# A decoder step's feed-forward: the first four hidden chunks of each layer by plain products

**Profile.** How to read it: one execution, slowest core, us unless ns; L and a number is a source line. 1 busy time by engine, 2 the same in 40 slices (tenths; PEclk the granted TensorE clock), 3 DMA queues, 4 the chain that set the end, 5 groups by cost and what they waited for, 6 DMA issues and landing times.

```text
span 1564.9 us, 30168 instructions
## 1 busy us (share of the span) xinstructions
PE 1443.4 (92%) x11504; PEld 1356.2 (87%) x11504; DVE 1019.7 (65%) x1861; ACT 778.1 (50%) x1413; POOL 597.9 (38%) x528
## 2 busy tenths in 40 slices
PE   7999988976799999999899998999678999999978
PEld 6999964876799999998899696779678999999978
DVE  4044555457778788885551796753777888888654
ACT  4242754335545454543563456752455555454344
POOL 4664863251232332320346585415232232332113
PEclk9999987988999999999999999999789999999999
DMA  5322443330233333321234222213112323233122
GB/s 168 92 96 78 157 147 98 115 91 24 68 95 109 95 108 95 108 81 55 74 102 123 83 82 80 63 58 131 54 55 83 106 95 109 95 109 109 43 66 96
DMA packets 59166, 144.59 MB, mean 92 GB/s; under 512 B 5481, under 2 KB 20357, under 8 KB 58518
## 3 DMA queue, kind: packets, MB, share of 16 engines
q1 hardware_dynamic: 56614, 134.04, 27.6%
q10 hardware_dynamic: 2416, 8.72, 1.5%
HBM read 135.97 MB, written 6.76 MB: 91 GB/s over the span
## 4 chain that ended last, share of the span: by engine, by line
PE 77%; DVE 11%; ACT 4%; issue 3%; DMA 2%; POOL 2%; SPq 1%; DVEq 0%; ACTq 0%; POOLq 0%
PE PS L1134 27%; PE PS L932 24%; PE PS L1153 15%; PE PS L970 1%; DVE v_sum L2315 1%; PE PS L1055 1%; PE PS L1033 1%; PE PS L1201 1%; DMA kcA<-in_cache_k 1%; DVE sqsum L2226 1%; PE PS L1042 1%; ACT act_hi L1641 1%; DVE xn L2330 1%; DVE x L2415 1%; PE PS L1480 1%
## 5 line engine op out<-in xcount | busy, mean ns | idle before, releaser
L779 POOL TENSOR_TENSOR v_lo<-v_raw,v_hi 128x512 fp32r<-128x512 f32 x132 | 208.2, 1589 | 534.2 <-ACT v_hi L1788 534.2
L702 POOL TENSOR_TENSOR w_lo<-w_raw,w_hi 128x512 fp32r<-128x512 f32 x156 | 209.0, 1361 | 360.7 <-ACT w_hi L1630 352.0
L932 PE MATMUL PS<-act_hi,w_hi 128*128 128x260 f32 x1088 | 313.7, 288 | 0.6 <-DVE act_lo L2696 0.5
L932 PE MATMUL PS<-act_lo,w_hi 128*128 128x260 f32 x1088 | 307.2, 282 | 0.0
L932 PE MATMUL PS<-act_hi,w_lo 128*128 128x260 f32 x1088 | 307.0, 282 | 0.0
L1630 ACT ACTIVATE w_hi<-w_raw 128x1024 fp32r<-128x1024 f32 x122 | 128.5, 1054 | 240.2 <-PE PS L932 208.1
L1134 PE MATMUL PS<-act_hi,v_hi 128*128 128x260 f32 x704 | 205.1, 291 | 14.4 <-ACT pp L1762 8.9
L932 PEld LDWEIGHTS PS<-act_hi,w_hi 128*128 128x128 f32 x1088 | 204.7, 188 | 15.2 <-issue 13.0
L1153 PE MATMUL PS<-h_hi,w_hi 128*128 128x260 f32 x704 | 199.3, 283 | 14.0 <-DVE x L2415 14.0
L932 PEld LDWEIGHTS PS<-act_lo,w_hi 128*128 128x128 f32 x1088 | 204.8, 188 | 0.3
L932 PEld LDWEIGHTS PS<-act_hi,w_lo 128*128 128x128 f32 x1088 | 204.9, 188 | 0.0
(11 more groups left out here) (387 smaller groups left out, 3353.4 us busy)
## 6 DMA issues: line engine op xcount, KB each, us to landing
w_raw<-in_w SPq DMA_DIRECT2D x122, 512.0 KB, 3.8
v_raw<-in_w SPq DMA_DIRECT2D x88, 512.0 KB, 3.6
kcA<-in_cache_k SPq DMA_DIRECT2D x8, 512.0 KB, 6.7
biasC<-scratch_rows SPq DMA_DIRECT2D x12, 256.0 KB
vcA<-in_cache_v SPq DMA_DIRECT2D x4, 512.0 KB, 5.4
kcC<-in_pool_k SPq DMA_DIRECT2D x16, 128.0 KB, 2.7
vcC<-in_pool_v SPq DMA_DIRECT2D x16, 128.0 KB, 2.6
out_y<-x SPq DMA_DIRECT2D x7, 260.0 KB, 4.4
```

The costliest lines, as they stand in the source:

```text
L702: ins = pool.tensor_tensor(out[at], t[at], u[at], op)
L779: pool.tensor_tensor(v_lo[:, k, :], v_raw[:, place, at:at + DM // 2], v_hi[:, k, :].bitcast(F32), ALU.subtract).then_inc(S("up_pool"), 1)
L932: mm = pe.matmul(PS[:, 2 * place + half, 0:HALF], w[:, s, j * P:(j + 1) * P], r[:, c, cols], start=first and n == 0 and i == 0, stop=last ...
```

**Timings so far.**

| | us |
|---|---|
| time, median of 3 runs | 1563.86 (1562.88 to 1564.11) |
| the profiled execution's own time | 1566.72 |
| its span | 1564.9 |
| PE busy | 1443.4 (92%) |
| DVE busy | 1019.7 (65%) |
| ACT busy | 778.1 (50%) |
| POOL busy | 597.9 (38%) |
| chain that ended last, PE share | 77% |

**Reference program.**

```python
def ffn_ple(x, p_l, l, prm):                 # D_MODEL = 1024, D_FF = 2816
    hn = rmsnorm(x, prm['g_ffn'][l])
    x = x + (jax.nn.silu(hn @ prm['w_ff1'][l]) * (hn @ prm['w_ff3'][l])) @ prm['w_ff2'][l]
    u = rmsnorm(x, prm['g_ple'][l])
    return x + jax.nn.sigmoid(u @ prm['w_ple_gate'][l]) * (p_l @ prm['w_ple_proj'][l])
```

**Patch.**

`FS = 4`. Hidden chunks 0 to 3 of each layer are computed by plain products: for each chunk a gate block and a value block of 1024 by 128 weights, in the two weight slots that the output blocks use, against the whole normalized activation (96 matmuls a chunk where the block products have 84). The normalized chunks are split as wholes (act_hi, act_lo). T1 to T4 and the seven weight operands of chunk 4 are built while the plain chunks run. The block products, and with them the down steps, begin with chunk 4. The first plain block goes chunk by chunk; the last two run their second half first, since T1's parts overwrite part of the activation.

```diff
+FS = 4
+UP = 2 * FS
...
 # TensorE
+                def gate_and_value(f):
+                    for u in range(2):
+                        b = L["up"] + 2 * f + u
+                        if f:
+                            pe.wait_ge(S("up_dve"), count_of(UP_DVE, l, "ah"[u], f - 1))
+                        if f == 0 and u == 0:
+                            by_chunk(b, b % 2, 2, range(KC), arrived=act_chunk(3 * l + 1))
+                        elif f < FS - 1:
+                            block_products(b, b % 2, 2 + u, EVERY, act_hi, act_lo)
+                        else:
+                            second_half_first(b, 2 + u)
...
-                for f in range(FC):
+                for f in range(FS):
+                    gate_and_value(f)
+                for f in range(FS, FC):
                     g, m = f // DG - 1, 2 * (f % DG)
                     product("P1", f)
-                    if f:
+                    if f > FS:
                         product("P4", f - 1)
...
 # GpSimd
-                blocks(L["out"] + KC // 2, 2)
+                blocks(L["out"] + KC // 2, KC // 2 + UP - 2)
+                low(L["down"] - 2, (L["down"] - 2) % 2)
                 for k in MAIN:
-                    up_low(l, 0, k)
-                blocks(L["out"] + KC // 2 + 2, 2)
+                    up_low(l, FS, k)
+                low(L["down"] - 1, (L["down"] - 1) % 2)
...
 # ScalarE
-                act.wait_ge(S("w_used"), L["out"] + 1)
-                for k in MAIN + SUMS:
-                    up_high(0, k)
...
+                high(L["up"], L["up"] % 2)
                 act.wait_ge(S("w_used"), L["proj"])
...
+                for o in range(4, KC):
+                    project(o)
+                    normal_high(o - 4)
+                high(L["up"] + 1, (L["up"] + 1) % 2)
+                for c in range(4, KC):
+                    normal_high(c)
+                for f in range(FS):
+                    b = L["up"] + 2 * f + 2
+                    high(b, b % 2)
+                    gated(f)
+                    if f == FS - 3:
+                        for name in ("T2", "T3", "T4"):
+                            moving_high(name, 0)
+                            moving_high(name, 2)
+                    elif f == FS - 2:
+                        for k in MAIN + SUMS:
+                            up_high(FS, k)
+                    elif f == FS - 1:
+                        moving_high("T1", 0)
+                        moving_high("T1", 2)
+                    if f < FS - 1:
+                        high(b + 1, (b + 1) % 2)
+                    h_high(f)
...
 # VectorE
-                for k in SUMS:
-                    up_sum(0, k)
-                for k in SUMS:
-                    up_low(0, k)
                 add_squares(3 * l + 1, KC - 1)
...
+                normalized(0)
+                for c in range(1, KC):
                     normalized(c)
...
+                    normal_low(c - 1)
+                normal_low(KC - 1)
+                for i in (1, 2):
+                    for c in (0, 2):
+                        moving_sum(i, c)
+                for f in range(FS):
+                    if f == FS - 1:
+                        for k in SUMS:
+                            up_low(FS, k)
+                    gated(f)
+                    if f == 0:
+                        for i in (3, 4):
+                            for c in (0, 2):
+                                moving_sum(i, c)
+                    elif f == FS - 2:
+                        for k in SUMS:
+                            up_sum(FS, k)
+                    elif f == FS - 1:
+                        block_low(L["down"])
+                        moving_low("T1", 0)
+                        moving_low("T1", 2)
+                    h_of(f)
+                    h_low(f)
+                    if f == FS - 3:
+                        for name in ("T2", "T3", "T4"):
+                            moving_low(name, 0)
+                            moving_low(name, 2)
```

More of the change, by code:

```diff
@@ L41 @@
 B_PR0 = B_OUT0 + KC
-B_D0 = B_PR0 + 2
+B_UP0 = B_PR0 + 2
+B_D0 = B_UP0 + UP
 B_G0 = B_D0 + DN
@@ L46 @@
 B_PR1 = B_OUT1 + KC
-B_D1 = B_PR1 + 2
+B_UP1 = B_PR1 + 2
+B_D1 = B_UP1 + UP
 B_G1 = B_D1 + DN
@@ L120, in build @@
         t4_lo = sb("t4_lo", [P, 4, HALF], F32R, scope=sR)
+        sR.close()
+        sR = ExitStack()
+        t4_sum = sb("t4_sum", [P, 4, HALF], scope=sR)
         sR.close()
@@ L258, in build @@
         t_hi = sb("t_hi", [P, 3, 4, HALF], F32R)
+        sT = ExitStack()
+        t23_sum = sb("t23_sum", [P, 2, 4, HALF], scope=sT)
+        sT.close()
         t_lo = sb("t_lo", [P, 2, 4, HALF], F32R)
@@ L314, in build @@
         BX, BY, BZ = 0, 1, 2
-        UP_ORDER = []
-        for f in range(FC):
-            UP_ORDER += [("P1", f)] + ([("P4", f - 1)] if f else []) + [(n, f) for n in ("P5", "P2", "P6", "P3", "P7")]
-        UP_ORDER.append(("P4", FC - 1))
         MAIN = (V_A11, V_A12, V_A22)
         SUMS = (V_S1, V_S2, V_S4, V_S3)
[L325 to L333, removed]
-            more = f + 1 < FC
-            if f:
-                UP_ACT += [("high", V_S3, f), ("p1", f)]
-                UP_DVE += [("c22", f - 1), ("low", V_S3, f), ("c21", f - 1), ("h", f - 1), ("p15", f)]
+        UP_ORDER = [("B12", 0)]
+        for f in range(FS, FC):
+            UP_ORDER += [("P1", f)] + ([("P4", f - 1)] if f > FS else []) + [(n, f) for n in ("P5", "P2", "P6", "P3", "P7")]
+        UP_ORDER.append(("P4", FC - 1))
+        UP_POOL = [("low", k, FS) for k in MAIN]
+        UP_ACT = [("pp", o) for o in range(KC)]
+        UP_DVE = [("xn", c) for c in range(KC)] + [("t", 1, 0), ("t", 1, 2), ("t", 2, 0), ("t", 2, 2)]
+        for f in range(FS):
+            UP_ACT += [("e", f, i) for i in range(3)]
+            UP_DVE += [("low", k, FS) for k in SUMS] if f == FS - 1 else []
+            UP_DVE += [("a", f)]
+            if f == 0:
+                UP_DVE += [("t", 3, 0), ("t", 3, 2), ("t", 4, 0), ("t", 4, 2)]
+            if f == FS - 2:
+                UP_ACT += [("high", k, FS) for k in MAIN + SUMS]
+                UP_DVE += [("sum", k, FS) for k in SUMS]
+            UP_ACT += [("h_high", f)]
+            UP_DVE += [("h", f), ("h_low", f)]
+        for f in range(FS, FC):
+            more = f + 1 < FC
+            if f > FS:
+                UP_ACT += [("high", V_S3, f)]
+                UP_DVE += [("c22", f - 1), ("low", V_S3, f), ("c21", f - 1), ("h", f - 1)]
+            UP_ACT += [("p1", f)]
+            UP_DVE += [("p15", f)]
             if more:
@@ L341, in build @@
                 UP_DVE += [("sum", V_S1, f + 1)]
-            if f:
+            if f > FS:
                 UP_ACT += [("high", V_A22, f), ("h_high", f - 1)]
                 UP_POOL += [("low", V_A22, f)]
-                UP_DVE += [("h_low", f - 1), ("u2", f)]
+                UP_DVE += [("h_low", f - 1)]
+            UP_DVE += [("u2", f)]
             if more:
@@ L437, in build @@
         LAYERS = (
-            dict(out=B_OUT0, down=B_D0, proj=B_PR0, gate=B_G0, w_up=W_UP0, w_down=W_DN0, w_proj=W_PR0, w_gate=W_G0),
-            dict(out=B_OUT1, down=B_D1, proj=B_PR1, gate=B_G1, w_up=W_UP1, w_down=W_DN1, w_proj=W_PR1, w_gate=W_G1),
+            dict(out=B_OUT0, up=B_UP0, down=B_D0, proj=B_PR0, gate=B_G0, w_up=W_UP0, w_down=W_DN0, w_proj=W_PR0, w_gate=W_G0),
+            dict(out=B_OUT1, up=B_UP1, down=B_D1, proj=B_PR1, gate=B_G1, w_up=W_UP1, w_down=W_DN1, w_proj=W_PR1, w_gate=W_G1),
         )
@@ L443, in build @@
         FREE_V = 8 + D_ALL + 8
-        NORMED = (0, 8, 22, 30, 38, 52)
+        NORMED = (0, 8, 24, 32, 40, 56)
         IN = (
@@ L560, in layer_weights @@
                 L = LAYERS[l]
-                weights(L["out"] + 2, L["out"] + 4, 46 * l)
+                weights(L["out"] + 2, L["proj"], (W_OUT1 - B_OUT1) * l)
+                weights(L["proj"], L["up"], L["w_proj"] - L["proj"])
+                weights(L["up"], L["up"] + 4, L["w_up"] - L["up"])
                 for name, n in ((("kv_out", 32), ("s_out", 16)) if l == 0 else (("kv_out", 80),)):
                     sp.wait_ge(S(name), n)
-                sp.wait_ge(S("w_used"), L["out"] + 1)
-                for n in range(3):
+                for n in range(UP, UP + 3):
                     up_block(l, n)
[L567 to L572, removed]
+                weights(L["up"] + 4, L["down"], L["w_up"] - L["up"])
+                down_weights(l, 0)
+                up_block(l, UP + 3)
+                down_weights(l, 1)
+                for f in range(FS, FC):
                     if f + 2 < FC:
                         up_block(l, 2 * f + 4)
-                    if 4 <= f and f - 2 < DN:
+                    if f - 2 < DN:
                         down_weights(l, f - 2)
@@ L773, in up_low @@
             def up_low(l, f, k):
-                n = 2 * f + (k == V_A22)
-                place = (2 * FC * l + n) % 3
+                place = (2 * (FC - FS) * l + 2 * (f - FS) + (k == V_A22)) % 3
```

(155 more changed lines are left out.)

31 lines of the change are left out of this document (12 added, 19 removed).

**Predicted.** TensorE bounds the long middle of each feed-forward part, but waits at its start. Per layer 18, 40.3, 7.2 and 2 us make 67.5 against 105.0 and 104.2, saving 74 in all: 1490 us, range 1478 to 1508.

**Effect.** The kernel now needs 3.3% less time.

| | before | after |
|---|---|---|
| time, median (lowest to highest), us | 1563.98 (1562.88 to 1566.05) | 1512.15 (1509.67 to 1513.09) |
| span of the profiled execution, us | 1564.9 | 1510.9 |
| last output product to first down product, layer 0, us | 105.0 | 79.0 |
| the same, layer 1, us | 104.2 | 78.7 |

The ratio is 0.9665, 95% interval 0.9648 to 0.9681: 51.8 us less, where 74 were forecast (1490 us, range 1478 to 1508). The two stretches of the earlier trace rows give 26.0 and 25.5 us, which is the gain to within the scatter.

The account below looks back on a forecast made before the run.

Parts of the forecast that it names:

- Where the bound lies: Last output block to first down product: TensorE busy 74 of 105.0 and 104.2 us; 37.5 and 36.7 saved, work behind unchanged.
- A plain chunk is cheaper than a block chunk without down steps: Feed-forward start: a block chunk without down products takes 15.7 us for 84 matmuls; plain blocks take 46.0 us for 384 matmuls.
- The first plain block ends 18 us after the last output product: Projection starts at once, 4.3 us before the norm sum; VectorE's chunks and low parts then pace the block, 10.4 us.
- Stalls of 2 us in the seven further blocks: Seven blocks of 5.75 us, 40.3; 2 us allowed where operand building delays a weight block on ScalarE or GpSimd.
- Sixty block products in 7.2 us, all behind them unchanged: Block products up to the first down product take 7.2 us; behind that point the work is the same.
- The way to a slower kernel: First plain block leaves TensorE partly idle, plain products go at half clock: twice 46 us more, about 1582 us; slower 0.03.

**Why the prediction was right in direction and too large.**

The change made the kernel 51.8 us faster (1512.15 us, ratio 0.9665, interval 0.9648 to 0.9681); 74 us and a range of 1478 to 1508 us were forecast. The cause of the gain: at the start of each feed-forward part TensorE waited for operands that VectorE, ScalarE and GpSimd build, 31.0 of 105.0 us in layer 0; with plain products at that place it waits 7.6 of 79.0. The other 2.6 of the 26.0 us gained there are TensorE's own time, 74.0 us before and 71.4 after although it has 48 matmuls more, at a granted clock of 0.84 before and 0.94 after. No run has the new order without any plain chunk, so what the plain products give by themselves is shown only for the fourth chunk (below). The forecast was too large because two terms of its sum were too small, the first plain block and the stalls behind it.

- **Where the bound lies: right.** The forecast put the whole gain between the last output block and the first down product; those stretches shrank by 26.0 and 25.5 us. GpSimd's order is not what counts most: with its low parts of the projection's weights put first in the kernel before, and nothing else changed, the kernel took 1553.93 us, 10 less, since VectorE's sums still stood ahead of the norm.
- **A plain chunk is cheaper than a block chunk without down steps, though it has 12 matmuls more: right, the size less sure.** Two plain blocks take 11.56 us. With three plain chunks in place of four the kernel took 1519.04 us, 6.9 more. The block chunk there lasted 13.2 us, not the 15.7 read from the kernel before, and the sixty block products behind it took 1.6 us longer at a granted clock of 0.83.
- **The first plain block ends 18 us after the last output product: wrong, 25.0.** The forecast summed VectorE's instructions at the durations of a stretch where GpSimd was idle: eight of 0.69 and eight of 0.61 us, 10.4. They took 15.1, which is 4.7 of the 7.0 us missed. Three of them lasted 1.8 us beside GpSimd's low parts of the weights, and VectorE waited 1.2 us for ScalarE's first high part, a wait that the forecast put at nothing. Another 1.4 us lie behind the sequence: in layer 0 the block's last 18 matmuls took 4.2 us at a granted clock of 0.59. About 1.1 us lie ahead of it: the projection, forecast to start at once, started 0.84 us late. With GpSimd's low parts of the first two plain blocks cut to 8 columns, and the rest of them left out, no instruction of 1.7 us was left, the block ended after 21.3 us, and the kernel took 1503.15 us, 9.0 less. The Trainium skill, page "SBUF — State Buffer", section "Who interferes with whom", says that a VectorE instruction with two inputs in SBUF contends with a GpSimd instruction that reads SBUF, and that what they contend for is an exclusive lock. The trace agrees: a VectorE instruction of 0.7 us took 1.80, its end at 346.6 lying 0.6 behind the end of GpSimd's pair at 346.05.
- **Stalls of 2 us in the seven further blocks: wrong, 6.5.** They took 46.8 us in place of 40.3. The eighth block's weights waited on ScalarE behind the high parts of chunk 4's sums, and those behind VectorE's low parts of T2 to T4: TensorE stood for 3.5 us, then ran 48 matmuls in 8.7 us at a granted clock of 0.66, where 5.8 is their time at 1.00. With that block's weights put ahead of the operands that wait and the low clock behind it were gone and the kernel took 1499.64 us, 12.5 less. The order is not the whole of it: three of the sums lasted 1.67 to 1.78 us beside GpSimd's low parts and 0.68 to 0.69 with the weights put first, when GpSimd was idle, so 3.0 us on the way to the eighth block's weights come from the same collision as in the first block. How much of the wait would be left without it, in the old order, was not run.
- **Sixty block products in 7.2 us, all behind them unchanged: right.** 7.20 us measured, and the two stretches hold 51.5 of the 51.8 us gained.
- **The way to a slower kernel, all plain products at half the clock: did not come.** The granted clock was low in two short pieces, 4.2 and 8.7 us of layer 0's 79.0.

The misses, 7.0 and 4.5 us in layer 0 (6.8 and 4.4 in layer 1), make 22.7 us, which is the distance from 1490 to 1512. With both edits together (the eighth block's weights first, GpSimd's low parts cut to 8 columns) the kernel took 1491.67 us. That this meets 1490 so closely is partly chance. With the low parts cut the first block still ended 3.3 us a layer later than forecast, and with the weights first the way on to the first down product took 48.5 us where the sum had 49.5. Together that is 2.3 us a layer, so by these two traces 1494.6 us would be expected (an estimate). Stretches outside moved by a few us between traces: the last output product of layer 0 ended at 333.6 us in the changed kernel and at 331.8 and 332.4 with one or the other edit, though both edits stand behind it.

**What to carry to other kernels.**

Where a faster algorithm needs prepared operands, let the plain form run first and prepare under it: 96 extra matmuls (11.5 us) bought 52 us here. In such a stretch write down for each engine what stands in its queue ahead of the next thing that TensorE needs; one weight block behind seven operands cost 12.5 us. Take VectorE's durations from a stretch in which GpSimd is as busy as it will be, or price each overlap as the remaining time of GpSimd's instruction plus VectorE's own: by the trace 1.2 plus 0.7 us (an estimate), where 1.76 to 1.80 were measured. The trace before already held such a stretch: four VectorE low parts of 1.7 us each beside GpSimd, where one alone took 0.69.

**What the runs showed of the hardware.**

A wait of TensorE was followed by nearly as much loss again: behind 3.5 us of idle time 2.9 us were lost at the lower clock (8.7 us for 5.8). The granted clock there was 0.50 for 6.0 us, the lower of its two levels (1.2 GHz), and 1.00 (2.4 GHz) behind that. It is not regular. In the first plain block TensorE waited 2.3 and then 0.3 us, and 0.59 was granted over the block's last 4.2 us in layer 0 of the changed kernel. With the eighth block's weights moved the waits were the same, and the block ended at 1.00 in layer 0 and at 0.50 (its last 3.0 us) in layer 1 of the same execution. Busy DMA engines alone do not account for the low clock: their share was 0.97 in that piece of the changed kernel, at 0.59, and 0.97 in the same piece with the weights moved, at 1.00.

VectorE and GpSimd held each other up: a VectorE instruction on two tensors of 128 by 520 took 0.7 us alone and 1.76 to 1.80 beside GpSimd's low parts, and GpSimd's own four instructions there took between 1.29 and 1.77 us for the same 128 by 512 work.
